# Thirteen neighbourhood projection tiles placed inside the latent attention

**Profile.** How to read it: one execution, slowest core, us unless ns; L and a number is a source line. 1 busy time by engine, 2 the same in 40 slices (tenths; PEclk the granted TensorE clock), 3 DMA queues, 4 the chain that set the end, 5 groups by cost and what they waited for, 6 DMA issues and landing times.

```text
span 1739.1 us, 28317 instructions
## 1 busy us (share of the span) xinstructions
PE 1610.1 (93%) x11686; PEld 1489.9 (86%) x11686; DVE 949.3 (55%) x1480; ACT 664.1 (38%) x1045; POOL 148.3 (9%) x107
## 2 busy tenths in 40 slices
PE   5878897899999999999988799978999999999998
PEld 3755895589999999999967569946999999999998
DVE  3653346856555545654584433497566456554553
ACT  4554533753422322232244454357433222332231
POOL 1002102520000000000010030064000000000000
PEclk9898998999999999999999899989999999999999
DMA  9440443311222222223534205341222222222211
GB/s 312 156 144 1 72 142 103 112 47 52 76 94 70 69 81 73 73 73 116 191 106 135 85 1 119 106 155 50 73 74 73 73 73 73 73 73 73 91 55 61
DMA packets 150856, 160.14 MB, mean 92 GB/s; under 512 B 16390, under 2 KB 132808, under 8 KB 150728
## 3 DMA queue, kind: packets, MB, share of 16 engines
q1 hardware_dynamic: 150024, 158.13, 29.7%
q10 hardware_dynamic: 576, 0.16, 0.0%
q0 software_dynamic: 128, 0.05, 0.0%
HBM read 153.41 MB, written 4.65 MB: 91 GB/s over the span
## 4 chain that ended last, share of the span: by engine, by line
PE 78%; DVE 11%; ACT 6%; issue 3%; DMA 1%; ACTq 0%; DVEq 0%; SPq 0%
PE ps L1552 33%; PE ps L1895 26%; PE ps L1645 10%; PE ps L1617 2%; PE ps L1669 2%; PE ps L1532 1%; DVE extrema L1306 1%; PE ps L1578 1%; ACT pt_c L788 1%; DVE extrema L1289 1%; PE ps L1722 1%; PE ps L1700 1%; DMA ada_own<-in_w_ada 1%; DVE mod L1147 1%; DVE w_lo L1134 1%
## 5 line engine op out<-in xcount | busy, mean ns | idle before, releaser
L788 ACT ACTIVATE w_hi<-w_raw 128x2048 fp32r<-128x2048 f32 (+1 forms) x90 | 169.9, 1887 | 333.8 <-PE ps L1552 324.3
L1348 DVE SCALAR_TENSOR_TENSOR xT<-ps,mod,xT 128x128 f32<-128x128 f32 (+2 forms) x432 | 190.0, 440 | 195.8 <-PE ps L1552 183.9
L1134 DVE TENSOR_TENSOR w_lo<-w_raw,w_hi 128x2048 fp32r<-128x2048 f32 (+1 forms) x90 | 203.1, 2257 | 140.4 <-ACT w_hi L788 138.9
L1895 PE MATMUL ps<-xa_hi,w_hi 128*128 128x320 f32 (+1 forms) x1024 | 236.1, 312 | 0.0
L1895 PE MATMUL ps<-xa_lo,w_hi 128*128 128x320 f32 (+1 forms) x1024 | 235.2, 311 | 0.0
L1895 PE MATMUL ps<-xa_hi,w_lo 128*128 128x320 f32 (+1 forms) x1024 | 235.1, 311 | 0.0
L1552 PE MATMUL ps<-z_hi,w_hi 128*128 128x320 f32 x1024 | 233.7, 310 | 0.9 <-DVE xT L1348 0.9
L1552 PE MATMUL ps<-z_lo,w_hi 128*128 128x320 f32 x1024 | 233.4, 309 | 0.0
L1552 PE MATMUL ps<-z_hi,w_lo 128*128 128x320 f32 x1024 | 233.3, 309 | 0.0
L1106 ACT ACTIVATE z_relu<-z_relu,sink_shift 128x128 f32<-128x128 f32 (+1 forms) x128 | 72.2, 564 | 307.0 <-DVE z_relu L1452 304.9
L1895 PEld LDWEIGHTS ps<-xa_hi,w_hi 128*128 128x128 f32 x1024 | 173.5, 189 | 0.3
(11 more groups left out here) (241 smaller groups left out, 2364.4 us busy)
## 6 DMA issues: line engine op xcount, KB each, us to landing
w_raw<-in_mlp_w SPq DMA_DIRECT2D x64, 1024.0 KB, 5.2
ada_own<-in_w_ada SPq DMA_DIRECT2D x54, 512.0 KB, 4.5
w_raw<-in_w_in SPq DMA_DIRECT2D x14, 1024.0 KB, 7.8
ada_mix<-in_w_ada SPq DMA_DIRECT2D x21, 512.0 KB, 7.8
ada_room<-in_w_ada SPq DMA_DIRECT2D x15, 512.0 KB, 8.9
w_raw<-in_w_out SPq DMA_DIRECT2D x8, 768.0 KB, 5.3
ada_first<-in_w_ada SPq DMA_DIRECT2D x6, 512.0 KB, 9.1
x_in<-in_x_sample SPq DMA_DIRECT2D x1, 2048.0 KB, 8.6
```

The lines of the kernel that those rows point to most:

```text
L788: do(nc.scalar.activation(out, in_, ACT.Copy), sem)
L1134: do(V.tensor_tensor(w_lo[:, n % 2, 0:w], w_raw[:, n % 2, 0:w], f32(w_hi[:, n % 2, 0:w]), ALU.subtract), w_lo_ready)
L1348: do(V.scalar_tensor_tensor(dst, src, gate[:, m:m + 1], dst, ALU.mult, ALU.add), sem if last else None)
L1895: last = M.matmul(bank(b + a_, s1 - s0), w[r][:, k, c:c + P], x[:, k, s0:s1], start=k == 0 and q == 0, stop=k == KC - 1 and q == 2)
```

**Starting point.**

- time, median of 3: 1737.93 us (1737.55 to 1741.01)
- profiled execution, its own time; its span: 1741.36 us; 1739.1 us
- TensorE / VectorE / ScalarE / GpSimd busy: 93% / 55% / 38% / 9%
- layer 0, latent attention, 131 to 176 us: TensorE busy 38.29 of 45 us, granted clock 0.81 (0.50 from 135 to 147.5 us, 1.00 from 154 us)
- 176 to 225 us: TensorE busy 44.88 of 49 us, clock 1.00
- 225 to 250 us: TensorE busy 25.00 of 25 us
- layer 1, 985 to 1030 us: TensorE busy 40.60 of 45 us, clock 0.82
- copies of naq tiles 0 and 1 start at: 122.96 and 125.83 us

**Task.**

```python
h = rms_norm(x, p['norm1']) * (1 + sc1) + sh1
na_q, na_k, na_v, pool_in, mla_cq, mla_ckv, mla_kpe, swa_q, swa_k, swa_v = jnp.split(h @ p['w_in'], offs, axis=-1)
na_q, na_k = rms_norm(na_q, g_q), rms_norm(na_k, g_k)
q = rms_norm(heads(rms_norm(mla_cq, g) @ p['mla_w_uq'], 4), p['mla_q_norm'])
k, v = mla_expand_kv(ckv, kpe, p)
o_mla = softmax(q k^T * 96 ** -0.5) v
o_na, o_pool, o_swa = ...
x = x + g1 * (concat(o_na, o_pool, o_mla, o_swa) @ p['w_out'])
x = channel_mlp(x, sh2, sc2, g2, p)
```

**Patch.** The naq tiles 2 to 4 and all tiles of nak and nav (thirteen) are projected inside the latent attention, one in each of its thirteen steps, between the transposes and the values, into a bank of PSUM that the scores leave free. For that the scores of the two heads lie packed side by side, with one signal for the pair, one maximum over both heads, and the next pair's scores wait for both exponentials. The splits of U+4 stand ahead of the attention, those of U+5 and U+6 inside it, that of U+7 behind it. nav and swq get staging places of their own.

```diff
@@ SyncE @@
-                for n in (4, 5, 6):
+                for n in range(4, 9):
                     load_weights(U + n)
...
-                load_weights(U + 7)
-                load_weights(U + 8)
@@ ScalarE @@
                 square(l, "k")
+                split_hi(U + 4)
                 ada_ticks(late, late_ticks(l, 3))
                 act.wait_ge(gcol_dma, 32 * (l + 1))
                 for h in range(4):
@@
-                attention(l, "C")
-                unit(3, "naq", lambda t: st[:, 0, t, :], 256, first=2, tiles=4, split=False)
-                unit(3, "naq", lambda t: st[:, 0, t, :], 256, first=4)
+                def filler(j):
+                    n, t = in_c[j]
+                    evacuate(l, n, t, places[n][:, t, :], 256)
+                    if j in (3, 9):
+                        split_hi(U + {3: 5, 9: 6}[j])
+
+                attention(l, "C", {j: lambda j=j: filler(j) for j in range(len(in_c))})
                 square(l, "naq")
-                unit(4, "nak", lambda t: st[:, 1, t, :], 256, "naq")
+                split_hi(U + 7)
+                unit(6, "swq", lambda t: st_swq[:, t, :], 256, tiles=2, split=False)
+                root(l, "naq")
                 square(l, "nak")
+                unit(6, "swq", lambda t: st_swq[:, t, :], 256, first=2, tiles=3, split=False)
+                root(l, "nak")
+                unit(6, "swq", lambda t: st_swq[:, t, :], 256, first=3, split=False)
                 turn(l, "naq", 0)
                 turn(l, "naq", 1)
-                unit(5, "nav", lambda t: st[:, 0, t, :], 256, "nak")
                 turn(l, "nak", 0)
                 turn(l, "nak", 1)
-                unit(6, "swq", lambda t: st[:, 1, t, :], 256)
                 square(l, "swq")
@@ VectorE @@
-                    if kind == "C":
-                        for h in range(2):
-                            dve.wait_ge(scored, signals(i, h))
-                            do(V.tensor_reduce(mx[:, i % 2, h:h + 1], s[:, h, :], AX_X, ALU.max))
...
+                    if kind_list == "C" and j in (4, 10):
+                        split_lo(45 * l + {4: 5, 10: 6}[j])
@@
+                split_lo(U + 4)
                 attention(l, "C")
-                split_lo(U + 4)
-                split_lo(U + 5)
                 norm(l, "naq")
-                split_lo(U + 6)
+                split_lo(U + 7)
                 norm(l, "nak")
-                split_lo(U + 7)
                 split_lo(U + 8)
@@ TensorE @@
                     if kind == "C":
+                        if i > todo[0][0]:
+                            pe.wait_ge(exp_done, signals(i - 1))
                         for h in range(2):
-                            if i > todo[0][0]:
-                                pe.wait_ge(exp_done, signals(i - 1, h))
...
                     if lag <= j < len(todo) + lag:
                         turn(*todo[j - lag])
+                    if kind_list == "C" and j in between:
+                        between[j]()
                     if j >= lag + 1:
                         values(*todo[j - lag - 1])
@@
-                attention(l, "C", {10: lambda: more_naq(2), 11: lambda: more_naq(3)})
-                project(l, U + 3, "naq", range(4, NT))
-                project(l, U + 4, "nak")
+                attention(l, "C", {j: lambda j=j: filler(j) for j in range(len(in_c))})
+                pe.wait_ge(exp_done, signals(pair_at[(l, "C", 3, 1)]))
+                project(l, U + 6, "swq")
                 pe.wait_ge(pt_ready, did["pair"])
...
-                project(l, U + 5, "nav")
...
-                project(l, U + 6, "swq")
                 project(l, U + 7, "swkv")
```

More of the change, by code:

```diff
@@ L185, in hybrid_kernel, with signals, proj_bank @@
     pair_at = {p: i for i, p in enumerate(pairs)}
-    def signals(i, h=1):
-        before = sum(2 if p[1] == "C" else 1 for p in pairs[:i])
-        return before + (h + 1 if pairs[i][1] == "C" else 1)
+    def signals(i):
+        return i + 1
+    in_c = [("naq", t) for t in range(2, NT)] + [(n, t) for n in ("nak", "nav") for t in range(NT)]
+    def proj_bank(i):
+        _, n, t = proj[i]
+        return CQ_BANKS[t] if n == "cq" else 3 if (n, t) in in_c else i % 2
     base = (nc.sbuf_base + 63) // 32 * 32
@@ L215, in hybrid_kernel @@
     w_lo = sb("w_lo", [P, 2, WU], F32R)
+    ada_own_at = top[0]
     ada_own = sb("ada_own", [P, OWN, AR, AC])
@@ L291, in hybrid_kernel @@
     sq_st = at("sq_st", T1 + 2560, [P, NT, 256])
+    st_nav = at("st_nav", ada_own_at, [P, NT, 256])
+    st_swq = at("st_swq", A0 + 1280, [P, NT, 256])
     rope_tmp_q = at("rope_tmp_q", A0 + 8192, [P, 2, 4, 4, HD])
@@ L429, in st_of @@
                 return k_st[:, :, :, :].rearrange("p t h w -> p (t h) w")
-            b = {"naq": 0, "nak": 1, "nav": 0, "swq": 1, "swkv": 0}[n]
             if n == "swkv":
-                return st[:, b, :, 0:128].rearrange("p t (h w) -> p t h w", w=HD)
-            return st[:, b, :, :].rearrange("p t (h w) -> p (t h) w", w=HD)
+                return st[:, 0, :, 0:128].rearrange("p t (h w) -> p t h w", w=HD)
+            x = {"naq": st[:, 0, :, :], "nak": st[:, 1, :, :], "swq": st_swq[:, :, :]}[n]
+            return x.rearrange("p t (h w) -> p (t h) w", w=HD)
         def sq_of(n):
@@ L471, in scores @@
             if kind == "C":
-                return ps[:, 0:2048].rearrange("p (h n) -> p h n", h=2)[:, :, 0:n]
+                return ps[:, 0:2 * n].rearrange("p (h n) -> p h n", h=2)
             off = 1024 * (i % 2)
@@ L663, in _ @@
                       .then_inc(bias_dma, 16)
-                load_weights(U + 7)
-                load_weights(U + 8)
                 sp.wait_ge(p_read, proj_at[(l, "nav", NT - 1)] + 1)
-                sp.dma_start(nav_rows[l].rearrange("(t p) d -> p t d", p=P), st[:, 0, 1:NT, :]).then_inc(nav_dma, 16)
-                sp.dma_start(a_vx[:, 0, :], st[:, 0, 0, :]).then_inc(nav_dma, 16)
-                sp.dma_start(o["na_v_new"][0, l].rearrange("t h d -> t (h d)"), st[:, 0, 0, :]).then_inc(out_st0, 16)
+                sp.dma_start(nav_rows[l].rearrange("(t p) d -> p t d", p=P), st_nav[:, 1:NT, :]).then_inc(nav_dma, 16)
+                sp.dma_start(a_vx[:, 0, :], st_nav[:, 0, :]).then_inc(nav_dma, 16)
+                sp.dma_start(o["na_v_new"][0, l].rearrange("t h d -> t (h d)"), st_nav[:, 0, :]).then_inc(out_st0, 16)
                 sp.wait_ge(st_normed, norm_at(l, "nak") + 1)
@@ L678, in _ @@
                 load_weights(U + 10)
+                sp.wait_ge(out_st0, 48 * l + 16)
                 load_adas(48 * l + 32, range(OWN))
@@ L865, in evacuate @@
                 act.wait_ge(p_done, i + 1)
-                src = bank(CQ_BANKS[t] if n == "cq" else i % 2)
+                src = bank(proj_bank(i))
                 if n == "ukv":
@@ L912, in turn, with attention @@
                     copy(d_k[:, :], trans_view(i, NTOK + PAST), t_act)
-            def attention(l, kind_list):
+            def attention(l, kind_list, between={}):
                 lag = LAG[kind_list]
@@ L919, in exps @@
                     kind = pair[0]
-                    act.wait_ge(max_ready, signals(i, 0))
+                    act.wait_ge(max_ready, signals(i))
                     ring = LAG["C" if kind == "C" else "AD"]
@@ L929, in exps @@
                     for h in range(2):
-                        act.wait_ge(max_ready, signals(i, h))
                         do(nc.scalar.activation(probs(i, pair)[:, h, :], scores(i, pair)[:, h, :], ACT.Exp,
@@ L933, in exps @@
                                                 accum_out=lsum[:, i % 3, h:h + 1]),
-                           exp_done if h or kind == "C" else None)
+                           exp_done if h else None)
                 def take_turned(i, pair):
@@ L961, in attention @@
                         take_turned(*todo[j - lag])
+                    if j in between:
+                        between[j]()
                     if j >= lag + 1:
@@ L1034, in _ @@
                     turn(l, "k", h)
-                attention(l, "C")
-                unit(3, "naq", lambda t: st[:, 0, t, :], 256, first=2, tiles=4, split=False)
-                unit(3, "naq", lambda t: st[:, 0, t, :], 256, first=4)
+                places = {"naq": st[:, 0], "nak": st[:, 1], "nav": st_nav, "swq": st_swq, "swkv": st[:, 0]}
+                def filler(j):
[4 more added lines that the diff above has]
+                attention(l, "C", {j: lambda j=j: filler(j) for j in range(len(in_c))})
                 square(l, "naq")
-                unit(4, "nak", lambda t: st[:, 1, t, :], 256, "naq")
+                split_hi(U + 7)
+                unit(6, "swq", lambda t: st_swq[:, t, :], 256, tiles=2, split=False)
+                root(l, "naq")
                 square(l, "nak")
+                unit(6, "swq", lambda t: st_swq[:, t, :], 256, first=2, tiles=3, split=False)
+                root(l, "nak")
+                unit(6, "swq", lambda t: st_swq[:, t, :], 256, first=3, split=False)
                 turn(l, "naq", 0)
```

(58 more changed lines are left out.)

**Effect.** Slower: a run takes 0.57% more time than it did.

| | before | after |
|---|---|---|
| time, median | 1738.69 us (1737.55 to 1741.01, 4 runs) | 1748.28 us (1746.70 to 1750.38, 4 runs) |
| profiled execution, its own time; its span | 1741.36 us; 1739.1 us | 1746.88 us; 1745.0 us |
| layer 0, keys' squares start | 109.35 us | 108.28 us |
| layer 0, first scores | 131.60 us | 142.54 us |
| layer 0, VectorE's window sums of the pool start | 281.42 us | 284.27 us |

The change made the kernel slower by 9.6 us. The ratio of the times is 1.0057, with a 95% interval of 1.0041 to 1.0073.

A forecast was written before the change was run, and what follows sets the result against it. VectorE and ScalarE were taken to pace the attention before, TensorE after. Per layer 11 us lost ahead of it against 9 saved, 2 to 3 us lost in both layers, gave 1743 us, range 1729 to 1757.

The forecast's parts named there:

- The sign: Whole kernel against the kernel before: slower 0.48, faster 0.28, within 0.2% 0.24.
- The landing: Ahead of the attention: nak's weights land at 119 to 121 us, leaving ScalarE 9 to 11 us late.
- That nothing takes the delay up: Ahead of the attention: the key norm's root and the attention start late with ScalarE, by 9 to 11 us.
- TensorE's clock: TensorE idles ahead of the attention, so its clock may fall ahead of two tiles: 0 to 5 us more.
- The saving: Attention with eleven new tiles: 80 us instead of 91, drain loses about 2 us; 9 us saved a layer.
- The sum: Per layer 11 us lost against 9 saved, 2 to 3 us net loss, in both layers.
- The way to the other side: Weights land at 118 us, tiles keep the clock high: 13 us saved against 9 lost, 1730 us.

**Why the prediction was nearly right, and which terms were off.**

The prediction set a delay ahead of the attention (ScalarE held by the load of weights that it now splits early) against a saving in it (tiles that fill TensorE's waits), and gave the delay the upper hand: 1743 us, slower by 5 us, where 1748.28 us was measured, slower by 9.6 us. The direction and the mechanism held. The sign was no safe call: slower had a chance of 0.48, and it hung on a difference of 2 to 3 us between two terms of some 10 us, each of which was off by up to 1.1 us.

**The main cause.** ScalarE was told to split the weights of nak (the keys of the neighbourhood attention) into their high part right behind the squares for the norm of the latent attention's keys, and these weights had not landed. Their place was free from 72.53 us, when VectorE had done with the unit before them, but SyncE's queue issues their load only behind eight adaLN loads, the last of which wait for slots that TensorE frees just ahead of that point: it was issued at 109.80 us, and ScalarE, free at 110.40 us, stood 8.33 us for it. Behind that split stands ScalarE's copy of the adaLN row that TensorE needs ahead of the query transposes, so the whole front of the attention moved. With the split alone taken back behind the key norm's root, where ScalarE is idle (it waited there 1.28 us for the weights in layer 1 and not at all in layer 0), the kernel took 1726.22 us (ratio 0.9928, 0.9900 to 0.9957); with that split alone added to the kernel before it took 1757.99 us beside 1737.16 us. With the load issued ahead of the adaLN loads, and the split where the change put it, it took 1728.54 us (ratio 0.9952, 0.9933 to 0.9971). The three together settle it: the early split costs about 21 us in the two layers, most of it the wait for the landing, and the rest of the change is worth about 11 us. What the packed scores with one signal for the pair take or give in these 11 us was not run by itself.

The Trainium skill (DMA: Bandwidth & Descriptors, "Queues, rings and completion order") says that on each DMA engine the descriptors of one queue are consumed in ring order. The trace fits that: with adaLN loads ahead of it that load of 1 MB took 8.9 us from its issue to ScalarE's start, against a median of 5.3 us for the same size in the channel MLP. Three adaLN loads of 512 KB were issued from 108.29 us on, just ahead of it; with its own bytes that is 2.6 MB, which at the 299 GB/s of that stretch I estimate at 8.8 us.

**The landing.** It was put at 119 to 121 us by the bytes moved behind the issue at 111.01 us, with ScalarE late by 9 to 11 us. (The rows shown ahead of the forecast have only the issue, not the three adaLN loads in front of it; the trace of before has these from 109.4 us on.) Measured: ScalarE began at 118.74 us in a trace in which the squares came 1.1 us earlier and the issue 1.2 us, which makes it 119.9 us by the times of before, and the row copy came 10.2 us later after the squares. Right.

**That nothing takes the delay up.** The root of the key norm and with it the first scores were said to move by the same amount. They moved by 12.0 and 12.1 us. Right, and with the next term on top.

**TensorE's clock.** A fall of the clock ahead of two naq tiles was given 0 to 5 us. The clock did fall, to a mean of 0.62 from 110 to 122 us, in which TensorE was busy 0.58 us, and 0.77 in the next 10 us. But it cost 1.7 us in the adaLN matmuls and query transposes, and nothing in the two tiles, whose copies still start 2.87 us apart (133.90 and 136.77 us).

**The saving.** It was put at 9 us a layer, from a step that costs 7.8 us with a tile in it and a drain that loses 2 us. Measured: 8.1 and 9.5 us. (The 7.8 us are 4.7 us for a pair, 2.87 us for its tile and a share of 3 us between steps.) The full step was shorter, 7.57 us, since TensorE kept full clock and hardly waited in it. But the end was dearer: GpSimd's division of the last pair came late, for 2.3 us of TensorE's wait, and the transposes of nak waited 3.6 us for its norm. That the saving came near 9 us with both of them off is in part luck. The waits:

```profile
PE ps L1537 <- DVE st L1251: 3.6, 1, 3.6
PE ps L1706 <- POOL pr_c L757: 2.3, 1, 2.3
PE ps L1675 <- ACT pr_c L935: 2.2, 3, 1.3
```

These rows are TensorE's waits of the kernel after from 142 to 285 us (who waited for whom, us in total, times, longest). Part of the saving is clock and not the place of the tiles. The forecast took 5.44 us for the step of all eight wide pairs; that holds for the last ones, but the first, at a granted clock of 0.50, started 6.2 to 6.7 us apart (135.16, 141.34, 147.51 and 154.19 us). When the early split was added to the kernel before and no tile was moved, the attention happened to run at a mean of 0.90 in layer 0 and 0.88 in layer 1 instead of 0.81, and its last scores came 4.5 and 2.4 us sooner after its first. How much of the 8.1 and 9.5 us is clock was not parted.

**The sum.** What was off is the size of the net loss, put at 2 to 3 us a layer. The delay was 12.0 and 12.1 us instead of 11, the saving 8.1 and 9.5 us instead of 9: 3.9 + 2.6 = 6.5 us by these marks, and 5.9 us between the spans. The medians lie 9.6 us apart, since the traced execution of before (1741.36 us) was longer than its four others and that of after (1746.88 us) one of its shortest. The time of the kernel before goes with its mean granted clock: in ten further executions it took from 1733.46 us at 0.973 to 1742.61 us at 0.965. Why the clock differs between executions no trace here shows.

**The way to the other side** was given as weights that land at 118 us and a clock that stays high, for 1730 us, 13 us saved against 9 lost a layer. The clock did stay high in the attention (0.98), but the saving was 8.1 and 9.5 us, and the landing came at 119.9 us by the times of before. Without the early split the kernel would have been faster by 10.9 us, as the run with the split moved showed.

**What to carry to other kernels.**

An instruction that is moved earlier waits for everything it needs, its data's load too: look up when that load is issued, and what stands ahead of it in its queue, before giving it a place in an engine that works in order. A wait on an engine that is 38% busy costs its full length when the row behind it feeds the engine that sets the pace. And a saving in one stage and a loss ahead of it can hide each other in the total: marks at the ends of the stages part them.

**What the runs showed of the hardware that was not expected.**

Two kinds of VectorE's instructions and GpSimd's division stop each other. GpSimd's division of a full pair takes 2.32 us in every step but the last, where it meets VectorE's split of the next weights (start, duration, engine, operation; kernel after):

```profile
165.66 2.32 POOL L757 TENSOR_TENSOR pr_c<-pr_c,totals 128x1280 f32<-128x1280 f32 x1 [7.25 <-DVE totals L1325]
...
167.08 0.93 DVE L1312 TENSOR_SCALAR extrema<-extrema 128x2 f32<-128x2 f32 x1
...
211.06 2.29 DVE L1145 TENSOR_TENSOR w_lo<-w_raw,w_hi 128x2048 fp32r<-128x2048 f32 x1
...
211.17 4.36 POOL L757 TENSOR_TENSOR pr_c<-pr_c,totals 128x1280 f32<-128x1280 f32 x1 [7.18 <-DVE totals L1325]
```

VectorE's split ends at 213.35 us and the division at 215.53 us, 2.18 us later, so it did little beside the split. The other way round, VectorE's scaling of two maxima, 0.17 us when alone, took 0.93 us and ended at 168.01 us, when the division had ended at 167.98 us. In four steps of layer 0 it began beside a division, and each time it ended within 0.03 us of the division's end; in the others it took 0.17 us. The Trainium skill (SBUF — State Buffer, "SBUF: two separate sides") says that VectorE's instructions in a two-port mode, or with two inputs in SBUF, and GpSimd's share a pair of ports under an exclusive lock, where the loser fully blocks. The times of both rows agree: the split has two inputs in SBUF; that the scaling, which has one, ran in such a mode no row shows.

TensorE's clock can stay at half under a load that the records call busy: before, from 135 to 141 us it was busy 5.06 of 6 us, from 141 to 147.5 us 5.69 of 6.5 us, and granted 0.50 in both. In the kernel after, with a projection tile in each step, it was granted 1.00 from 132 to 210 us. A tile in each step does not secure that: with the split moved back, the same attention was granted 0.60 from 134 to 140 us, busy 5.68 of 6 us, and 1.00 from 140 to 176 us.
